# Routing the tokens inside the next tile's out-projection, with the norm's gain folded into the router's weights and its root applied to the logits

**Trace summary.** The page is one execution under the profiler, slowest core; times in us unless marked ns, Lnnn a source line. Parts: engine busy times, 40 slices in busy tenths (PEclk is TensorE's granted clock), DMA queues, the critical chain, the costliest instruction groups (busy, mean ns, idle before and its releaser), DMA issues.

```text
span 1253.2 us, 18084 instructions
## 1 busy us (share of the span) xinstructions
PE 1210.0 (97%) x6276; PEld 1010.6 (81%) x6276; DVE 925.3 (74%) x953; ACT 705.2 (56%) x866; POOL 405.0 (32%) x397
## 2 busy tenths in 40 slices
PE   6999998999999999899999999999999999999998
PEld 5888987788778888578888888888888888876886
DVE  4122876677793325789999999999999999987452
ACT  5221415555662213357778777777778777765221
POOL 2110007655150000124454445543554345432000
PEclk9999999999999999999999999999999999999999
DMA  7985301101353211489999999999999999985521
GB/s 258 275 246 157 87 35 68 68 34 41 95 213 115 84 60 63 143 314 387 381 373 376 387 365 366 382 381 378 386 394 391 402 398 398 381 332 202 168 97 54
DMA packets 81409, 305.01 MB, mean 243 GB/s; under 512 B 32306, under 2 KB 35074, under 8 KB 53584
## 3 DMA queue, kind: packets, MB, share of 16 engines
q1 hardware_dynamic: 71136, 286.50, 62.2%
q0 software_dynamic: 10224, 17.85, 3.8%
HBM read 281.70 MB, written 42.13 MB: 258 GB/s over the span
## 4 chain that ended last, share of the span: by engine, by line
PE 54%; DVE 3%; DMA 1%; ACT 1%; issue 1%; SPq 0%; DVEq 0%; ACTq 0%; POOLq 0%
PE ps L491 17%; PE ps L489 17%; PE ps L490 17%; PE ps L1982 3%; DMA mem<-in_p_prompt 1%; PE ps L1989 1%; ACT whl L1371 0%; DMA mem<-h_rows,mem 0%; DVE whl L454 0%; DVE mem L1821 0%; PE ps L2343 0%; ACT whl L1268 0%; DVE mem L1813 0%; DVE whl L457 0%; DVE mem L1812 0%
## 5 line engine op out<-in xcount | busy, mean ns | idle before, releaser
L454 DVE TENSOR_TENSOR whl<-mem,whl 128x2048 fp32r<-128x2048 f32 x203 | 464.2, 2288 | 28.8 <-ACT whl L1268 21.3
L489 PE MATMUL ps<-whl,ahl 128*128 128x512 f32 x1136 | 449.6, 396 | 7.2 <-DVE ahl L454 6.0
L491 PE MATMUL ps<-whl,ahl 128*128 128x512 f32 x1136 | 437.8, 385 | 0.0
L490 PE MATMUL ps<-whl,ahl 128*128 128x512 f32 x1136 | 437.2, 385 | 0.0
L1268 ACT ACTIVATE whl<-mem 128x2048 fp32r<-128x2048 f32 x198 | 379.8, 1919 | 96.3 <-PE ps L491 96.3
L489 PEld LDWEIGHTS ps<-whl,ahl 128*128 128x128 f32 x1136 | 215.2, 189 | 49.8 <-DVE whl L457 6.8
L491 PEld LDWEIGHTS ps<-whl,ahl 128*128 128x128 f32 x1136 | 214.3, 189 | 43.5
L490 PEld LDWEIGHTS ps<-whl,ahl 128*128 128x128 f32 x1136 | 215.0, 189 | 39.1
L976 POOL DMA_INDIRECT y_rows<-mem x35 | 92.6, 2645 | 293.7 <-DVE mem L1861 292.8
L1052 ACT ACTIVATE mem<-mem 128x1024 bf16<-128x1024 f32 (+1 forms) x45 | 39.6, 881 | 151.1 <-DVE mem L1770 97.4
L971 POOL DMA_INDIRECT mem<-h_rows,mem x36 | 101.1, 2809 | 66.2 <-DVE mem L1835 34.3
(11 more groups left out here) (241 smaller groups left out, 1307.1 us busy)
## 6 DMA issues: line engine op xcount, KB each, us to landing
mem<-in_w_e_gate SPq DMA_DIRECT2D x66, 1024.0 KB, 7.5
mem<-in_w_e_up SPq DMA_DIRECT2D x66, 1024.0 KB, 7.5
mem<-in_w_e_down SPq DMA_DIRECT2D x66, 1024.0 KB, 7.7
x_parts<-ahl SPq DMA_DIRECT2D x9, 1024.0 KB, 6.3
ahl<-x_parts SPq DMA_DIRECT2D x9, 1024.0 KB, 4.9
mem<-in_x_prompt SPq DMA_DIRECT2D x16, 512.0 KB, 4.1
mem<-y_rows SPq DMA_DIRECT2D x14, 512.0 KB, 5.7
mem<-in_w_in SPq DMA_DIRECT2D x4, 1024.0 KB, 11.2
```

The costliest lines, as they stand in the source:

```text
L454: return which.tensor_tensor(out, full, hi.bitcast(F32), ALU.subtract)
L489: nc.tensor.matmul(out, act_hi, whl[:, 0, w_at], start=first, stop=False)
L490: nc.tensor.matmul(out, act_hi, whl[:, 1, w_at], start=False, stop=False)
L491: return nc.tensor.matmul(out, act_lo, whl[:, 0, w_at], start=False, stop=last)
```

**Starting point.**

| what | value |
|---|---|
| time, median of 3 runs | 1252.72 us (1251.61 to 1253.76) |
| the profiled execution's own time | 1255.38 us, span 1253.2 us |
| TensorE busy | 1210.0 us (97%) |
| VectorE, ScalarE, GpSimd busy | 74%, 56%, 32% |
| DMA busy in the expert loop, 600 to 1100 us | 0.97 to 1.00 of the 16 engines |
| TensorE busy in 600 to 1100 us | 500.00 us of 500 |
| ScalarE split of an expert's weight chunk, 128x2048 (L1268) | 1.92 us mean |
| ScalarE square sum, 128x1024 (L1052) | 0.88 us mean |
| VectorE residual add, 128x1024 (L1770), at 488.80 us | 1.23 us |
| ScalarE copies of a turned tile, 2 of 128x512 (L1279), at 491.12 us | 1.06 us |
| GpSimd root, L860 and L861, at 491.30 us | from 491.30 to 492.12 us |

**Task.**

```python
x = x + mixed                                     # mixed: the out-projection
h = rms_norm(x, lp['g_ffn']).reshape(B * T, D)    # x * rsqrt(mean(x*x) + EPS) * g
lc = h @ w_coarse + b_coarse                      # 4 groups
lf = einsum('nd,gde->nge', h, w_fine) + b_fine    # 8 experts in each
# top group, its two best experts, weights; tokens sorted by expert
x = x + moe_ffn(h, idx, wts, w_e_gate, w_e_up, w_e_down)
gate = sigmoid(rms_norm(x, g_ple) @ w_ple_gate)
return x + gate * (p @ w_ple_proj)
```

**Modification.** The gain `g_ffn` is loaded once more, with a channel to each partition, and GpSimd multiplies the router's weights by it. TensorE turns the residual itself, not the normed rows, and the logits are multiplied by the tile's root when VectorE takes them from PSUM. Turning and router of tile t-1 stand inside the products of tile t (behind 12 and behind 36 of its 48). The last tile's residual is added in two halves, and its normed rows (`hb`) are made by GpSimd in two operations instead of by VectorE in one. Of the projections of `p`, the first is no longer cut in two, the second stands behind the routing's sums, and the fifth behind the tables' products; ten idle products are gone.

```diff
--- before.py
+++ after.py
@@ -113,6 +113,7 @@
         ss2, rs2, nmean = take(NT), take(NT), take(NT)
         same = take(CG)
         gains = take(2 * KD)
+        gffn_cols = ebk[:, 0:KD]
         epsm = take(NT)
         assert top[0] <= CONST, top[0]
         top[0] = CONST
@@ -545,7 +546,7 @@
             return J % 4
 
         J_PLE = job(NE, 5) + 1
-        LOADS = NH + NKV + 2 + 3 + 1 + NG + 2
+        LOADS = NH + NKV + 2 + 3 + 1 + NG + 2 + 1
 
 
 
@@ -689,6 +690,7 @@
                              a["w_fine"][0, g].rearrange("(k p) e -> p k e", p=P)).then_inc(s_ld, 16)
             sp.dma_start(rbias[:, 0:NG], a["b_coarse"][0].partition_broadcast(P)).then_inc(s_ld, 16)
             sp.dma_start(rbias[:, NG:NR], a["b_fine"][0].rearrange("g e -> (g e)").partition_broadcast(P)).then_inc(s_ld, 16)
+            sp.dma_start(gffn_cols, a["g_ffn"][0].rearrange("(k p) -> p k", p=P), allow_slow_non_contiguous=True).then_inc(s_ld, 16)
             load_chunk(9)
             sp.wait_ge(s_ut, 1)
             sp.wait_ge(s_uos, 16 * 2)
@@ -953,10 +955,16 @@
             link(pool, "pool", nc.gpsimd.memset(tri, 1.0))
             nc.gpsimd.affine_select(out=tri, in_=tri, compare_op=ALU.is_gt, fill=0.0, base=0,
                                     pattern=[[1, P]], channel_multiplier=-1).then_inc(s_const, 1)
+            pool.wait_ge(s_ld, 16 * LOADS)
+            nc.gpsimd.tensor_tensor(wr, wr, gffn_cols.unsqueeze(2).broadcast_to([P, KD, NR]), ALU.mult).then_inc(s_const, 1)
             for t in range(NT):
                 pool.wait_ge(s_hs, t + 1)
-                pool.wait_ge(s_h, t)
-                rstd(r1, ss1, 1.0 / D, s_hr, t + 1)
+                rstd(rsx[:, t:t + 1], ssx[:, t:t + 1], 1.0 / D, s_hr, t + 1)
+            pool.wait_ge(s_hr, NT)
+            pool.wait_ge(s_gm, 16 * 3)
+            pool.wait_ge(s_hst[TS % 2], 16 * (TS // 2))
+            link(pool, "pool", nc.gpsimd.tensor_scalar(hb[TS % 2], R[:, TS, :], rsx[:, TS:NT], None, ALU.mult))
+            nc.gpsimd.tensor_tensor(hb[TS % 2], hb[TS % 2], gffn, ALU.mult).then_inc(s_h, 1)
 
             def col(table, v):
                 return table[:, v:v + 1] if isinstance(v, int) else table[:, bass.ds(v, 1)]
@@ -1267,26 +1275,33 @@
                     act.wait_ge(s_use, used)
                 nc.scalar.activation(whl[:, 0, slot * CH:(slot + 1) * CH], raw[c], ACT.Copy).then_inc(s_mhi, jobs)
 
-            for t in range(NT + 2):
+            def x1_turned(t):
+                if t >= 1:
+                    act.wait_ge(s_rl, t)
+                for h in range(2):
+                    act.wait_ge(s_ht, 2 * t + h + 1)
+                    nc.scalar.activation(hT[:, (1 - h) * C:(2 - h) * C], bank(7 - h), ACT.Copy).then_inc(s_hT, 1)
+
+            def x1_square(t):
+                act.wait_ge(s_x1, t + 1 if t < TS else NT + 1)
+                if t >= 1:
+                    act.wait_ge(s_hs, t)
+                square_sum(R[:, t, :], junk_of(x1_junk, D), ssx[:, t:t + 1], s_hs)
+
+            for t in range(NT):
                 if t + 1 < NT:
                     for h in range(2):
                         x_hi(2 * NT + t + 1, h, h)
-                if t >= 2:
-                    if t >= 3:
-                        act.wait_ge(s_rl, t - 2)
-                    for h in range(2):
-                        act.wait_ge(s_ht, 2 * (t - 2) + h + 1)
-                        nc.scalar.activation(hT[:, (1 - h) * C:(2 - h) * C], bank(7 - h), ACT.Copy).then_inc(s_hT, 1)
-                if t == NT:
-                    p_turned(0)
-                    p_turned(1)
-                    act.wait_ge(s_w, NT)
-                    expert_hi(0, 0, 0, 16, None)
-                if t < NT:
-                    act.wait_ge(s_x1, t + 1)
-                    if t >= 1:
-                        act.wait_ge(s_hr, t)
-                    square_sum(R[:, t, :], junk_of(x1_junk, D), ss1, s_hs)
+                if t >= 1:
+                    x1_turned(t - 1)
+                if t < TS:
+                    x1_square(t)
+            act.wait_ge(s_w, NT)
+            expert_hi(0, 0, 0, 16, None)
+            x1_turned(TS)
+            x1_square(TS)
+            p_turned(0)
+            p_turned(1)
 
             expert_hi(1, 1, 1, 16, None)
             act.wait_ge(s_rta, 1)
@@ -1760,31 +1775,37 @@
                 lo_part(nc.vector, whl[:, 1, at], whl[:, 0, at], raw[c]).then_inc(s_mlv, jobs)
 
             SPLIT = 6
-            for t in range(NT + 2):
-                if t + 1 < NT:
-                    for h in range(2):
-                        x_lo(2 * NT + t + 1, h, h)
-                if t < NT:
-                    dve.wait_ge(s_w, t + 1)
-                    dve.wait_ge(s_x[t % 2], 16 * ((2 * NT + t) // 2 + 1))
-                    nc.vector.tensor_tensor(R[:, t, :], banks2(4 - 2 * (t % 2)), xb[t % 2], ALU.add).then_inc(s_x1, 1)
-                if t == NT + 1:
-                    expert_lo(0, 0, 0)
+            def router_logits(t):
+                dve.wait_ge(s_rl, t + 1)
+                dve.wait_ge(s_hr, t + 1)
+                nc.vector.scalar_tensor_tensor(lg[:, t, :], bank(6, NR), rsx[:, t:t + 1], rbias, ALU.mult, ALU.add).then_inc(s_lg, 1)
+
+            for t in range(TS):
+                for h in range(2):
+                    x_lo(2 * NT + t + 1, h, h)
+                if t >= 1:
+                    router_logits(t - 1)
+                dve.wait_ge(s_w, t + 1)
+                dve.wait_ge(s_x[t % 2], 16 * ((2 * NT + t) // 2 + 1))
+                nc.vector.tensor_tensor(R[:, t, :], banks2(4 - 2 * (t % 2)), xb[t % 2], ALU.add).then_inc(s_x1, 1)
+                dve.wait_ge(s_hr, t + 1)
                 if t >= 2:
-                    dve.wait_ge(s_rl, t - 1)
-                    nc.vector.tensor_tensor(lg[:, t - 2, :], bank(6, NR), rbias, ALU.add).then_inc(s_lg, 1)
-                if t < NT:
-                    dve.wait_ge(s_hr, t + 1)
-                    if t >= 2:
-                        dve.wait_ge(s_hst[t % 2], 16 * (t // 2))
-                        dve.wait_ge(s_ht, 2 * (t - 1))
-                    dve.wait_ge(s_x1, t + 1)
-                    nc.vector.scalar_tensor_tensor(hb[t % 2], R[:, t, :], r1, gffn, ALU.mult, ALU.mult).then_inc(s_h, 1)
+                    dve.wait_ge(s_hst[t % 2], 16 * (t // 2))
+                dve.wait_ge(s_x1, t + 1)
+                nc.vector.scalar_tensor_tensor(hb[t % 2], R[:, t, :], rsx[:, t:t + 1], gffn, ALU.mult, ALU.mult).then_inc(s_h, 1)
                 if t == 2:
                     routing_constants()
                 if t == SPLIT + 1:
                     dve.wait_ge(s_lg, SPLIT)
                     select(0, SPLIT)
+            router_logits(TS - 1)
+            dve.wait_ge(s_w, NT)
+            dve.wait_ge(s_x[TS % 2], 16 * ((2 * NT + TS) // 2 + 1))
+            for h in (1, 0):
+                at = slice(h * C, (h + 1) * C)
+                nc.vector.tensor_tensor(R[:, TS, at], bank(4 + h), xb[TS % 2][:, at], ALU.add).then_inc(s_x1, 1)
+            expert_lo(0, 0, 0)
+            router_logits(TS)
 
             dve.wait_ge(s_lg, NT)
             select(SPLIT, NT)
@@ -2272,7 +2293,24 @@
                 if 1 in rows:
                     last.then_inc(s_3p, 1)
 
-            for t in range(NT + 2):
+            def x1_transpose(q):
+                pe.wait_ge(s_x1, q + 1)
+                pe.wait_ge(s_hT, 2 * q)
+                transposes(0, 1, R[:, q, :], 7).then_inc(s_ht, 1)
+                if q == TS:
+                    pe.wait_ge(s_x1, NT + 1)
+                pe.wait_ge(s_lg, q)
+                transposes(0, 0, R[:, q, :], 6).then_inc(s_ht, 1)
+
+            def router(q):
+                if q == 0:
+                    pe.wait_ge(s_const, 8)
+                pe.wait_ge(s_hT, 2 * q + 2)
+                for k in range(KD):
+                    last = nc.tensor.matmul(bank(6, NR), hT[:, k * P:(k + 1) * P], wr[:, k, :], start=(k == 0), stop=(k == KD - 1))
+                last.then_inc(s_rl, 1)
+
+            for t in range(NT):
                 n = 2 * NT + t + 1
                 if t + 1 < NT:
                     pe.wait_ge(s_c4, t + 2)
@@ -2280,49 +2318,32 @@
                     for h in range(2):
                         pe.wait_ge(s_xl, 2 * turned(n) - 1 + h)
                         transposes(0, h, R[:, t + 1, :], h).then_inc(s_xt, 1)
+                zb = 4 - 2 * (t % 2)
+                if t == 1:
+                    pe.wait_ge(s_c3, NT)
                 if t >= 2:
-                    q = t - 2
-                    pe.wait_ge(s_h, q + 1)
-                    pe.wait_ge(s_hT, 2 * q)
-                    transposes(0, 1, hb[q % 2], 7).then_inc(s_ht, 1)
-                    pe.wait_ge(s_lg, q)
-                    transposes(0, 0, hb[q % 2], 6).then_inc(s_ht, 1)
-                if t == NT:
-                    pe.wait_ge(s_x1, NT)
-                    pe.wait_ge(s_xl, 4 * NT)
-                    p_transpose(0)
-                    p_transpose(1)
-                if t == NT + 1:
```

(54 more changed lines are left out.)

**Effect.** New time over old: 1.0074, so slower.

The changed kernel takes 1262.22 us, median of 4 runs (1261.56 to 1264.06), beside 1253.24 us for the kernel before: a ratio of 1.0074 (95% interval 1.006 to 1.0088), 9.0 us slower. The profiled executions are 6.7 us apart (1262.1 and 1255.38 us; the one of before lay 2.1 us above its median).

The account below looks back on a forecast made before the run. The prediction bound the kernel by the chain from the out-projection through logits, routing and gather to the TensorE-busy expert loop; 2.0 us later routing plus 0.5 us output buffer made 2.5 us slower: 1255.2 us, between 1251.0 and 1259.0.

Parts of the forecast that it names:

- The out-projection's last product ends 2.7 us later: Out-projection: eight tiles routed within it instead of seven, so its last product ends at about 491.4 us, not 488.7.
- The last logits gain 1.8 us: Behind the out-projection: the last tile's logits come at about 497.0 us instead of 498.8, a gain of 1.8 us.
- What stands between the last product and the logits: Last tile's add, split, copies, square and root behind the out-projection, estimated at 5.3 us.
- GpSimd makes the rows in 5.5 us: Behind the last tile's root: two GpSimd operations over 1024 columns take 5.5 us together, done at 502.2 us.
- The load of p comes behind the rows' store and holds the exponential, so that the routing weights start 2.0 us later: Routing: third load of p lands at 505.6 us, exponential follows, weights possible at 507.8 us instead of 505.81.
- the first step: Out-projection: one router (1.7 us) and one turning (1.0 us) more before its last product, ending at about 491.4 us.
- The single output buffer may hold the first expert's split 0.5 us: Ahead of the expert loop: the last two projections hide in the gather, but their single buffer may cost 0.5 us.
- the output buffer's term: Ahead of the first expert: the last two projections' single output buffer may hold its split 0.5 us.
- the weights' term: Routing: it stalls on the late load of p and ends 2.0 us later than before, despite earlier logits.
- the logits' gain of 1.8 us: Last tile: logits at about 497.0 us instead of 498.8, through a shorter chain behind the out-projection's last product.

**Why the prediction was right on the direction and wrong on the size.**

**The outcome.** The change costs 9.0 us (0.74%), because work moved behind the last tile's logits runs into two waits. The larger: the projections of p were pushed behind the routing's tables, so that two of them leave back to back through a single output buffer just ahead of the first expert; put alone into the kernel before, these moves cost 6.4 us (1260.15 against 1253.79 us; 3.6 to 7.4 us by the ratio's interval), and letting ScalarE split the first expert's rows ahead of the copy that waits for the buffer left 2.1 us of that (1255.46 against 1253.34 us). The other: the last tile's normed rows on GpSimd; the same two GpSimd operations added alone to the kernel before, for nobody's use, cost 3.0 us (1256.46 against 1253.42 us). With both undone in the changed kernel it took 1255.1 us, beside 1252.83 us for the kernel before. The router inside the out-projection, the change's main part, gained nothing: the logits came at 498.51 us instead of 498.62 us.

Point by point:

- *The out-projection's last product ends 2.7 us later.* Wrong: 4.7 us. The prediction counted seven routers ahead of that product in the kernel before; the router of a tile stood behind the products there, so that it was six, against eight now. Two routers of 1.7 us and one turning of 1.0 us, plus 0.3 us, are the 4.7 us.
- *The last logits gain 1.8 us.* Wrong by the same step. What stands between the last product and the logits was sized rightly, 5.0 us for 5.3 us (9.8 us before), but it only gives back what the out-projection lost. (One term in it was read off a mean over two shapes: the 0.88 us of the square sum; over 128x1024 alone it takes 1.06 us.)
- *GpSimd makes the rows in 5.5 us.* Right: 2.86 and 2.34 us, done at 503.80 us (502.2 us was predicted). How 5.5 us came from the operations over 256 columns is not said; in proportion to the columns they would have given 7.1 us.
- *The load of p comes behind the rows' store and holds the exponential, so that the routing weights start 2.0 us later.* Right in kind: the load was issued at 504.33 us, and the weights waited 1.09 us for the exponential and started at 509.48 us, 3.7 us later (507.8 us was predicted). The 1.7 us more come from the first step: the root ended at 498.41 us and not at about 496.7 us, and rows, store, load and exponential followed it.
- *Nothing of GpSimd's work touches VectorE.* This was taken for granted and is wrong. VectorE's routing lost 2.7 us in two small operations while GpSimd worked. The kernel before with GpSimd's operations added shows 1.01 and 2.38 us for the same two. The Trainium skill has the mechanism, on the page "SBUF — State Buffer", section "SBUF: two separate sides": VectorE and GpSimd share a pair of ports under an exclusive lock, which an operation of VectorE with two SBUF inputs must have beside an operation of GpSimd that reads SBUF, and the one that comes second is blocked for the whole instruction. By that page a small operation would be held to the end of GpSimd's; the trace agrees for GpSimd's operation with two inputs (2.37 us, to its end), and differs for the one with one input, beside which one operation was held 0.5 us and the ones behind it ran at their usual 0.17 to 0.26 us. In the changed kernel the hold lies beside the late load, which by the program and the trace would have kept the weights waiting as long by itself; with the load put ahead of the rows' store they still started 2.6 us later than in the kernel before (508.39 us), by the hold alone, and nothing was gained (1262.69 against 1262.22 us).
- *The single output buffer may hold the first expert's split 0.5 us.* The mechanism was named, the size was wrong by a factor of six: 3.0 us in the trace. The store of the fifth projection landed 5.4 us after it could be issued (the copy done at 533.57 us, the next one started at 538.97 us), beside the gather and a weight load of 1 MB; in the kernel before, the median of five such stores was 2.7 us.
- *What it left out*: the clock. In the wait TensorE is nearly idle, and in three of four profiled executions it came out of it slower. In the kernel before with the moved projections TensorE worked 1.13 us of 535 to 540 us, and the granted clock was 0.50, the 1.2 GHz level, in 540 to 545 us; the first expert's products took 8.2 us instead of 5.6 us. With 24 idle products in the wait instead of 9 the clock stayed at 1.00, and the kernel lay 5.2 instead of 6.4 us above the kernel before, with intervals that overlap. The profiled execution of the changed kernel kept its clock there; whether its other runs did is not shown. That the timed difference (9.0 us) is above the profiled one (6.7 us) needs no such reason: the profiled execution of the kernel before lay 2.1 us above its median.

The forecast's sum of 2.5 us was 2.0 us for later routing weights and 0.5 us for the output buffer. By the traces the first expert started 7.4 us late: 3.7 us (the weights), 0.9 us (the tables' products behind late projections) and 3.0 us (the output buffer), less 0.2 us in the gather. So the step that failed most is the output buffer's term, 0.5 us for 3.0 us. The next is the weights' term, 1.7 us too small, since the out-projection's routers were miscounted and the logits' gain of 1.8 us did not come. The tables' products, put at nothing, took 0.9 us. The missing hold of VectorE does not enter this sum, as it lay beside the late load; it is why mending the load alone was worth nothing.

**What stays open.** The best version tried has the router inside the out-projection, the rows made by VectorE and ScalarE, and the loads and projections of p earlier. It started the first expert at 534.75 us, as the kernel before does (534.85 us), and still took 1254.5 us beside 1253.34 us (ratio 1.0012, 1.0003 to 1.0021). VectorE still waited 1.27 us for the tables' product there, so what the router inside the out-projection gains or costs by itself is not shown, nor where that 0.1% lies. What the lost clock costs in the timed runs is open too.

**What to carry to other kernels.**

Work that is taken out of the tail and put into a stage bound by the same engine gained nothing here: count what stood ahead of the stage's last instruction before and after. Fill-in work that leaves through one buffer must be done early: back to back, each piece waits for the store of the one ahead (5.4 us here), and whatever stands behind it in its engine's order pays; putting the critical operation ahead of the waiting copy was worth about 4 us in both kernels where it was tried, for one line. Work moved to an idle GpSimd isn't free while VectorE is on the critical path with operations of two inputs (3.0 us here).

**What the runs showed of the hardware that was not expected.**

- A GpSimd operation with two inputs over 128x1024 (2.34 us) stretched a VectorE operation of 0.18 us to 2.37 us; one with one input (2.86 us) stretched one of 0.17 us to 0.65 and to 1.01 us in two kernels. VectorE's other operations beside the latter, with one input or two, took their usual time (0.17 us over 128x12).
- A wait of 3.4 to 3.9 us, with TensorE nearly idle, left its granted clock at 1.00 in one profiled execution, at 0.50 in the 5 us behind it in two others, and at 0.87 and 0.79 in a fourth; with idle products in the wait it was 1.00.
- With two weight loads of 1 MB at an indirect gather of rows instead of one, the way from the tables to the turned rows was 10.3 instead of 6.7 us, in one kernel each.
